# The residual rows of a Hymba decoder step: an input of their own, loaded in the weights' queue

### Which function is being tuned?

```
u = rmsnorm(x);  q, k, v, z, xbc, dt = split(u @ w_in)
mix = concat(attention(q, k, v), ssm(z, xbc, dt))
h = x + mix @ w_out                                  # the residual add
h = h + square(relu(rmsnorm(h) @ w_up)) @ w_down
h = h + rmsnorm(p @ w_ple) * sigmoid(h @ w_ple_gate)
y = rmsnorm(h)
```

### Which lines change?

The own rows become an input of their own, `x_own`, in the layout of `ht`: 128 partitions x 1056 floats, one contiguous piece of 4224 bytes a partition. The load moves from ACT's queue to SP's, straight ahead of the first load into `K_SLOT`, behind the same three waits; the wait for `c_mm` goes. In each partition `ht` begins 512 bytes behind the end of the values `vtok`, which the product of `c_mm` reads, and shares no byte with them.

```
@@ sync
                 elif w >= W_TWO:
                     wait_dead(sp, SLOT[w])
+                    if SLOT[w] == K_SLOT:
+                        sp.dma_start(ht, d["x_own"]).then_inc(h_in, 16)
@@ scalar
-                if s == S_TWO + 1:
-                    act.wait_ge(k_out_done, 16)
-                    act.wait_ge(c_mm, NH)
-                    act.dma_start(ht, d["x"][:, :, PREV:PREV + N]).then_inc(h_in, 16)
@@ kernel
-            "x": feature_major(x), "p": feature_major(p), ...
+            "x": feature_major(x), "x_own": feature_major(x[PREV:PREV + N]), "p": feature_major(p), ...
```

More of the change, by code:

```diff
@@ L1840 @@
         ins.append({
-            "x": feature_major(x), "p": feature_major(p), "w": w_all, "w_dt": w_dt, "g_mix": np.ascontiguousarray(col(g_mix[0], KT)), "tables": tables(c),
+            "x": feature_major(x), "x_own": feature_major(x[PREV:PREV + N]), "p": feature_major(p), "w": w_all, "w_dt": w_dt, "g_mix": np.ascontiguousarray(col(g_mix[0], KT)), "tables": tables(c),
             "vectors": np.ascontiguousarray(np.concatenate([v[n] for n, _ in VECTORS], 1)),
```

### What did one profiled run look like?

One profiled execution on the slowest core, in us unless ns is written; L12 is line 12 of the kernel. 1 busy time (PEld: TensorE's weight loads), 2 busy tenths in 40 slices (PEclk: granted clock), 3 DMA queues, 4 the chain that ended last, 5 costly groups with the idle time before them and its releaser, 6 DMA issues.

```text
span 961.2 us, 14593 instructions; the slowest of 8 cores (942.5 to 961.2 us)
## 1 busy us (share of the span) xinstructions
PE 900.3 (94%) x5317; PEld 662.8 (69%) x5317; DVE 689.2 (72%) x574; ACT 528.3 (55%) x516; POOL 117.2 (12%) x111
## 2 busy tenths in 40 slices
PE   4989999999999999989958999999999999999996
PEld 4867998998899999987524555555555555454453
DVE  4887656366468774657928999888886877777784
ACT  5554634243122224637817767777766666665673
POOL 0011001023237520541000030000000000000000
PEclk9999999999999999999987999999999999999997
DMA  8664635336536573579996999999999999999990
GB/s 270 206 197 170 212 133 186 124 130 72 151 134 214 212 175 119 176 241 315 330 322 197 339 341 343 324 343 340 343 329 341 347 332 332 347 344 328 343 349 33
DMA packets 42021, 242.30 MB, mean 252 GB/s; under 512 B 9184, under 2 KB 9696, under 8 KB 15584
## 3 DMA queue, kind: packets, MB, share of 16 engines
q1 hardware_dynamic: 31104, 220.46, 68.8%
q0 software_dynamic: 4608, 16.78, 5.6%
q10 hardware_dynamic: 6240, 4.13, 1.6%
HBM read 239.19 MB, written 2.17 MB: 251 GB/s over the span
## 4 chain that ended last, share of the span: by engine, by line
PE 66%; DMA 18%; DVE 6%; issue 3%; ACT 3%; another core or an unknown queue 2%; POOL 0%; SPq 0%; ACTq 0%; DVEq 0%; POOLq 0%
PE ps L1385 25%; PE ps L1445 21%; DMA raw<-in_w 15%; PE ps L1449 11%; DVE wl L848 3%; ACT wh L538 2%; DMA page<-in_cache_v,pidx 2%; PE ps L1433 1%; DMA xt<-in_x 1%; PE ps L1499 1%; PE ps L1739 1%; PE ps L1679 1%; PE ps L1669 1%; PE ps L1567 1%
## 5 line engine op out<-in xcount | busy, mean ns | idle before, releaser
L848 DVE TENSOR_TENSOR wl<-raw,wh 128x2048 fp32r<-128x2048 f32 (+1 forms) x209 | 473.5, 2276 | 99.7 <-ACT wh L538 97.6
L538 ACT ACTIVATE wh<-raw 128x2048 fp32r<-128x2048 f32 (+1 forms) x209 | 391.2, 1886 | 101.3 <-DMA raw<-in_w 87.4
L1385 PE MATMUL ps<-uhl,wh 128*128 128x258 f32 x1600 | 205.3, 289 | 15.1 <-ACT wh L538 12.9
L1385 PEld LDWEIGHTS ps<-uhl,wh 128*128 128x128 f32 x1600 | 199.4, 193 | 20.6 <-issue 19.9
L1445 PE MATMUL ps<-wh,u 128*65 128x512 f32 x640 | 161.6, 394 | 1.2 <-ACT wh L538 0.6
L1445 PEld LDWEIGHTS ps<-wh,u 128*65 128x65 f32 x640 | 84.6, 136 | 58.7 <-issue 3.0
L1385 PE MATMUL ps<-uhl,wl 128*128 128x258 f32 x800 | 101.1, 283 | 0.0
L1385 PEld LDWEIGHTS ps<-uhl,wl 128*128 128x128 f32 x800 | 97.7, 189 | 0.5 <-issue 0.5
L1445 PE MATMUL ps<-wh,hid 128*65 128x512 f32 x384 | 96.8, 394 | 1.2 <-ACT wh L538 1.2
L1449 PE MATMUL ps<-wl,u 128*65 128x512 f32 x320 | 87.5, 395 | 2.9 <-DVE wl L848 2.7
L1445 PEld LDWEIGHTS ps<-wh,hid 128*65 128x65 f32 x384 | 51.2, 135 | 39.8 <-issue 5.2
(11 more groups left out here) (312 smaller groups left out, 749.8 us busy)
## 6 DMA issues: line engine op xcount, KB each, us to landing
raw<-in_w SPq DMA_DIRECT2D x203, 1024.0 KB, 17.4
xt<-in_x SPq DMA_DIRECT2D x3, 1032.0 KB, 14.7
raw<-in_w SPq DMA_DIRECT2D x6, 512.0 KB, 14.0
xt<-in_x SPq DMA_DIRECT2D x2, 516.0 KB, 8.8
tab<-in_tables ACTq DMA_DIRECT2D x1, 651.0 KB, 8.2
ht<-in_x ACTq DMA_DIRECT2D x1, 528.0 KB, 57.0
st<-in_state ACTq DMA_DIRECT2D x1, 512.0 KB, 9.9
out_ssm_p<-xdd ACTq DMA_DIRECT2D x1, 512.0 KB, 2.8
```

Source lines behind the costliest of these rows:

```text
L538: A(wh[HSLOT[w]][:, part_], raw[SLOT[w]][:, part_], ACT.Copy).then_inc(hi_done, 1)
L848: tt(wl[SLOT[w]][:, part_], raw[SLOT[w]][:, part_], wh[HSLOT[w]][:, part_].bitcast(F32), ALU.subtract).then_inc(lo_done, 1)
L1385: last = mm(ps[:, bank_pair(f) + i, 0:TH], block_of(w, k, lo), uhl[:, k, part_, i * TH:(i + 1) * TH], start=k == 0 and not lo and part_ == ...
```

### What were the times without the change?

| what | value |
|---|---|
| time, median of 3 runs | 965.29 us (964.96 to 967.69) |
| the profiled execution | 962.77 us |
| its span on the slowest core (core 7) | 961.2 us |
| spans of the eight cores | 942.5 to 961.2 us |
| busy share of core 7's span | PE 94%, DVE 72%, ACT 55%, POOL 12% |
| DMA, core 7 | 242.30 MB, 252 GB/s over the span |

### What did the forecast say?

The second part was taken as bound by the weights' stream. Pause shortfall plus 1.1 us for pieces gave ends of 950.3 to 952.5; the middle, 9.8 us under before, took 965.29 to 955.5 us, range 949.5 to 961.5.

### Did it help?

Faster: a run takes 1.0% less time than it did.

The changed kernel takes 955.76 us (median of 6 runs) against 965.2 for the kernel before beside it (6 runs): a ratio of 0.9897, 95% interval 0.9877 to 0.9918. A second measurement (experiment 8) gave 0.9909 (0.9883 to 0.9934); the mean of the two, 0.9903, is 9.4 us. Faster, as forecast, by the forecast's size (9.8). Ratios here leave disturbed executions out, medians include them; so in the experiments the ratio counts, and "us" worked out from it is the ratio times 965.

What follows compares the result with a forecast made beforehand.

Steps and rivals of the forecast that it cites:

- The bound, and the wait as the main cost: Second part: weights' stream is the bound; DVE's 18.3 us wait at the first add and PE's 16.0 us stop it.
- the sum that the prediction made for cores 0 and 7: Stream shortfall from 490 to 520 us against 338 GB/s: 9.8 us on core 7, 7.0 on core 0, plus 1.1 each.
- The date and the landing: `ht` issued on SP at 426.7 us, landing 8.8 us later, about 435.5, ahead of 487.2; both waits go.
- the far bound: New load as slow as the old, 57.0 us: lands at 483.7, still ahead of 487.2, so the waits go too.
- The queue was not what made the old load slow: ACT's queue landed 512 KB in 9.9 us; moving to SP alone saves ACT's 0.64 us, kernel stays at 965.
- What is pushed back and ACT, both nothing: One issue and at most 1.6 us transfer ahead of K_SLOT's unit, and ACT's lost issue of 0.64 us: costed at nothing.
- The pieces, 1.1 us: From 450 to 490 us, 264-byte pieces held the stream to 329 GB/s instead of 338; counted as 1.1 us gained.
- The ends of single cores: Spans to become 950.3 us on core 7, 952.5 on core 0, 950.4 on core 4, within 2.2 us.
- Lent bandwidth: From 490 to 520 us other cores moved part of a paused core's bytes; time 958.4 to 961.8 us; chance 0.12.
- Larger gain: Without the pause the stream runs at 341 instead of 338 GB/s from 490 to 930 us: 951.6 us; chance 0.12.
- hidden: Another wait takes the pause's place, or the load still comes after 487.2 us; time 965 us; chance 0.06.
- slower: All cores streaming, rate falls to 329 GB/s from 490 to 930 us, costing 11.7 us: 967.2 us; chance 0.04.

Runs made afterwards that it cites:

- experiment 8: The changed kernel measured once more, nothing altered, beside the others on the same chip: 955.14 us, ratio 0.9909 to the kernel before.
- Experiment 5: Changed kernel with the contiguous load on SP's queue issued late, behind the 26th unit of the second part: 966.13 us, ratio 1.0004 to the kernel before.
- experiment 6: Changed kernel with the contiguous load on SP's queue behind the 24th unit of the second part: 959.55 us, ratio 0.9950 to the kernel before.
- experiment 4: Kernel with the 264-byte pieces issued early on ACT's queue, plus the store of the values seven steps later: 960.47 us, ratio 0.9945 to the kernel before.
- experiment 1: Changed kernel without the contiguous input: the 2048 pieces of 264 bytes on SP's queue at the new date; 959.66 us, ratio 0.9930 to the kernel before.
- experiment 3: Old 264-byte pieces on ACT's queue, issued earlier and without the wait for the last attention product: 964.73 us, ratio 0.9999 to the kernel before.
- experiment 2: Changed kernel with the contiguous load back on ACT's queue at its old step, with its old waits: 956.98 us, ratio 0.9918 to the kernel before.
- experiment 7: Changed kernel with the dropped wait for the last attention product put back, on SP ahead of the load: 974.84 us, ratio 1.0089 to the kernel before.

### Why was the prediction right, and where its steps were not?

*The bound, and the wait as the main cost:* shown. Experiments 5 and 6 put the pause back in two sizes without the pieces, and the loss was the shortfall of 490 to 520 us each time, the sum that the prediction made for cores 0 and 7. That nothing but the wait counts is not shown (see the pieces, below).

*The date and the landing:* right. Landing after 6.9 us (taken 8.8), and no wait. That the far bound would do nearly as well is shown by experiment 4: 57.8 us and no wait on core 2, 61.4 us and a wait of 4.1 on core 1, neither of which stops PE for 3 us.

*The queue was not what made the old load slow:* this step failed. At about the same date the pieces land after 7.5 to 13.2 us in the weights' queue (experiment 1) and after 39.1 to 61.4 on ACT's (experiment 4). The prediction compared with 512 KB of state on ACT's queue, but what was slow was 264-byte pieces on a queue beside the running stream. For the time the queue then matters little, 958.2 and 959.7 us, as the long wait is gone in both; no run moves the old pieces to SP at the old date, so the 965 for that is not tested.

*What is pushed back and ACT, both nothing:* nothing showed against it; no pause of PE over 3 us from 440 to 520 us on any core.

*The pieces, 1.1 us:* the size is not settled. By the rates, as the term was made, 450 to 490 us rose from 326.5 to 338.4 GB/s on the mean of the cores: 1.4 us. But the second execution of the change had 335.0 there, and experiment 1, whose pieces had landed by 439, 327.3; so the stretch varies as much without pieces. By the times it is 2.6 us in the weights' queue (experiment 1) and 4.1 on ACT's (experiment 4), each uncertain by about 3. And the parts do not add up: the pause alone is worth 9.7, with pieces 12 to 14, the change only 9.4. That slower arrival leaves the ring more room during the pause, so that part of it is hidden, is argued and not tested.

*The ends of single cores:* this step failed. Predicted were 950.3 to 952.5 for cores 0, 4 and 7 together, core 4 2.0 us later than before. They ended at 951.0, 942.1 and 949.0: closer together than before (8.9 us from first to last, not 12.8), but far from 2.2, and core 4 ended 6.3 us earlier. Most of that is its start, shown by SP's timeline of core 4 before (its `K_SLOT` unit first) and now (`ht`, just ahead of that unit):

```profile
424.82 5.97 SPq L517 DMA_DIRECT2D raw<-in_w  x6
```

```profile
420.43 0.33 SPq L517 DMA_DIRECT2D ht<-in_x_own  x1
```

From there to the end it took 523.6 and now 521.7 us; core 7 534.5 (from 426.7) and now 523.1, 11.4 less (predicted 10.9); core 0 534.5 (from 426.1) and now 521.2, 13.3 less (predicted 8.1). The sum left out that a core's start of the second part differs by up to 10 us between cores and executions (ht: 420.4 to 429.8 in this one). Why core 0 gained 5 us more than its shortfall is open. Core 4 did give back its surplus (373 and now 341 GB/s), but it also gained from 450 to 490 us, 325 and now 341: 40 x 16 / 341 = 1.9 us, where the sum had 1.1. The last core now, 5, was not in the sum at all (950.6 before). That the total came out within 0.5 us, from one core's term about right, one too small and one with the wrong sign, is in part luck.

*Lent bandwidth:* the rival's mechanism may be there (core 4's 373 GB/s is 341 now), and it did not set the time. Over the executions behind the second ratio (14 of before, 5 of the change) the mean of the eight spans fell by 5.9 us (954.3 to 948.4; the rival had 6.9 as an average), the last core's by 9.3 (963.4 to 954.1), the first core's not at all (941.5 and 941.6). The pauses were unequal before: in the profiled execution the old load landed after 39.5 us on core 4 and 46.5 on core 2, where PE paused not at all and 5.2 us, and after 55.1 to 57.6 us on the six others, where PE paused 14.1 to 16.9. Cores 2 and 4 ended first; of the six, the two with the latest starts (0 and 7, 426.1 and 426.7) ended last. So the last cores had a whole pause to win and the first none. From its start a paused core took 531.3 to 534.5 us, the two others 522.5 and 523.6; now all eight take 518.0 to 526.5. Experiment 5 shows it from the other side: with the pause on all cores, the mean span was 959.0 where before on the same chip had 955.6, and the last core's was the same (964.0 and 963.6). That two cores share an HBM domain, in the Trainium skill's page "HBM Reference", section "Specifications (TRN2)", agrees with core 4's 373 GB/s in its neighbours' pause, though which core lent to which no run here shows.

*Larger gain, hidden, slower:* none came. The rates from 600 us on, 335 and 339 GB/s on core 5, are within 1% of before.

### What carries over to other kernels?

Where a stream is the bound, look first for what stops its queue: a pause of PE longer than the ring's slack, or a wait put into the queue itself (18 us for 20, though PE was busy meanwhile). Make a late operand's load contiguous, or issue it where its reader is far away, and look at what stands behind a load of many small pieces on the engine that issues it: that can stop the engine, and undo the gain. When the cores' pauses are unequal, the last cores can win more than the mean (9.3 us against 5.9 here), so cost the change on the last cores, each from its own start.

### What did the runs show of the hardware that I had not expected?

An issue behind a load of 2048 pieces of 264 bytes can be held, on either engine: 9.2 to 13.99 us on ACT (experiment 3, the eight cores) and 2.3 to 5.5 us on SP (experiment 1), where the same issues else took 338 and 327 ns. It is not held until the landing: in experiment 4 the same store, 41 us behind the pieces and 16 us ahead of their landing on core 2, took 344 ns. The Trainium skill's page "DMA: Bandwidth & Descriptors", section "Issuing engines are not separate DMA queues", calls the time to initiate a transfer usually small beside the transfer; experiment 3 is a case where it decided.

How soon the same 0.54 MB land depends on their pieces, and for small pieces on what their queue takes turns with. As 2048 pieces on ACT's queue they took 57.0 and 57.8 us beside the running stream, and 7.5 to 13.2 in the weights' queue. Contiguous they took 11.4 to 13.3 us on ACT's queue and 9.6 to 14.6 in the weights' queue, both beside the running stream (experiments 2, 5 and 6); the change's 6.9 goes with its date, as the DMA engines were 0.35 busy from 420 to 430 us, and in experiment 7, with the stream stopped, it was 3.4 to 5.6. The turns show in the packets of the two queues (q1 the weights', q10 ACT's; packets, MB, share): first before, core 7, 460 to 470 us, then experiment 3, core 3, 460 to 462 us:

```profile
q1 hardware_dynamic: 438, 3.19, 89.7%
q10 hardware_dynamic: 439, 0.12, 6.0%
```

```profile
q10 hardware_dynamic: 569, 0.32, 53.1%
q1 hardware_dynamic: 21, 0.11, 13.7%
```

While the weights' queue is full, one small piece goes for each piece of the weights, so 2048 of them wait for some 2048 x 8 KB = 16.8 MB, at 329 GB/s an estimate of 51 us; in the 57.0 us of before that queue moved 17.68 MB. Once PE's pause in experiment 3 had let that queue run empty, the last 1070 pieces went in 4 us, from 458 to 462; that is why they landed after 35.5 us there. The same page, section "Queues, rings and completion order", says that a DMA engine takes turns between queues packet by packet; the packets above agree. Core 4 is an exception in both runs with the pieces beside the stream (39.5 us before, 39.1 in experiment 4): from 452 to 460 us before, 1082 small pieces went beside 287 of the weights there, and no run shows why.
